# Moving the gate product and the diagonal of an expert step from ScalarE to VectorE, and the expert choice from pieces between steps to one piece, in a two-layer streaming encoder

## The chip, the core and the metric

The kernel runs on one core of one Trainium2 chip. The metric is the device time in microseconds of one execution; lower is better. Everything is float32. The kernel is written per engine: each engine has its own program, and the programs meet only at semaphores.

## The reference

One step of a two-layer encoder over 256 prompt frames and 32 frames of a running stream (D = 1024). Layer 0 mixes with gated DeltaNet and RG-LRU heads, layer 1 with differential attention (8 heads, 512 cached keys for the stream). Behind each mixer stands the part that the change is about, a product-key mixture of single-neuron experts:

```python
def block(xb):                                   # 8 heads, top 16 of 128 x 128 experts
    qry = (xb @ w_query).reshape(n, 8, 2, 128)
    sc = einsum('thpd,pnd->thpn', qry, sub_keys)
    s1, i1 = top_k(sc[:, :, 0], 16)
    s2, i2 = top_k(sc[:, :, 1], 16)
    top_s, sel = top_k(s1[..., :, None] + s2[..., None, :], 16)   # over 256 candidates
    idx = (i1 * 128 + i2) at sel
    gate = softmax(top_s)
    act = gelu(einsum('thed,td->the', u_emb[idx], xb))
    return einsum('the,thed->td', gate * act, v_emb[idx])
```

Every token reads 128 rows of `u_emb` and 128 of `v_emb` per layer, 8 KB for each pair. The outputs are the frames after a last RMS norm and the new states and caches.

## The kernel before

**Tokens and units.** The tokens lie in three tiles of 128 partitions: two of the prompt, and one that holds the 32 stream frames four times, so that each copy takes a quarter of their experts. The table `UNITS` lists six units of work, three per layer: stream tile (32 steps), first prompt tile (128), second prompt tile (128). That makes 576 steps, numbered `m`.

**A step** is one expert for each of 128 partitions:

- GpSimd (POOL) issues an indirect DMA that gathers one row of U and V, 8 KB, into each partition of slot `m % 8` of `UV` (1 MB). It waits for TensorE to release the slot, and it stages the indices of 8 steps at a time (`gather`, L512, L519).
- VectorE forms the dot product of U with the normed token in one instruction with an accumulator, into `dots` (`step`, L1161; the trace shows it as a custom instruction and an accumulator read).
- ScalarE takes the gelu (L721), multiplies it by the gate (L723, `cf`), and scales a stacked 64-wide identity by it into `DG` (L725). Once in 16 steps it copies the 16 gates into `gst` (L717).
- TensorE multiplies V by that diagonal and adds in PSUM banks 6 and 7 (L1536, four matmuls of 64x64 by 512, eight records in the trace), and releases the slot.

**The order of the work** is written out by hand, alike on each engine. `Steps.upto(m)` runs steps up to `m`, `Steps.loop` runs 8 passes of 16 steps in a hardware loop. Steps 0 to 32 (unit 0) run beside the last picks of layer 0; steps 32 to 160 are the first loop, steps 448 to 576 the second. The steps between, 160 to 448, stand among the mixer work of layer 1, by the table `PLAN`: so many steps ahead of each weight block, head or query block (`PACE`; 2.5 steps for each query block of the first part, 2 in the second). TensorE runs its steps two later than the others there (`PE_LAG = 2`). SyncE streams the weights, 512 KB a block, through four slots.

**A pick** (`pick`, L1111 on) is VectorE's choice of one head's 16 experts for one tile: maxima, indices and replacements over 2 x 128 scores, 256 candidate sums, the same over these, and index arithmetic. In the query stages of layer 1 picks stand in one piece between batches of steps. In the first loop each pass makes one pick of the second prompt tile's experts of layer 0 (`pick_tile1`), and there it is cut by hand: `pause()` runs one step between any two groups of its instructions.

**Waits inside an engine.** A `Chain` counts an engine's own instructions; `settle` waits for all added so far, `link` adds one and settles.

Of the kernel before, what the change touches and what calls it, by code (L numbers as in the profile page):

```python
# [26 lines left out]
NKEY = 128  # L27
PH = 8
WSLOTS = 4
UVS = 8  # L30
# [41 lines left out]
def build(nc, T):  # L72
# [6 lines left out]
    with ExitStack() as ctx:  # L79
# [82 lines left out]
        a = Arena()  # L162
# [86 lines left out]
        cf = sb("cf", [128, 8])  # L249
# [40 lines left out]
        class Steps:  # L290
# [20 lines left out]
            def loop(self, m0, n, first=None):  # L311
                assert m0 == self.m
                self.edge("begin")
                with self.eng.Fori(0, n) as i:
                    todo = iter(range(16))

                    def one():
                        self.step(m0 + next(todo), i)
                    if first is not None:
                        first(i, one)  # L320
                    for c in todo:
                        self.step(m0 + c, i)
                self.m += 16 * n
                self.edge("end")
# [219 lines left out]
        def _(eng):  # L544
# [166 lines left out]
            def step(m, i=None):  # L711

                c, o = m % 16, m % UVS
                if c == 0:
                    q = max(k for k in range(6) if UNITS[k][2] <= m)
                    g0 = UNITS[q][0] + m - UNITS[q][2]
                    s.activation(gst[:, :], gate[:, g0:g0 + 16] if i is None else gate[:, bass.ds(i * 16 + g0, 16)],  # L717
                                 ACT.Copy).then_inc(S("gates"), 1)
                    eng.wait_ge(S("gates"), m // 16 + 1 if i is None else i + (m // 16 + 1))
                eng.wait_ge(S("dots"), at(i, m + 1))  # L720
                s.activation(gl[:, o:o + 1], dots[:, o:o + 1], ACT.Gelu_apprx_tanh).then_inc(S("gelu"), 1)  # L721
                eng.wait_ge(S("gelu"), at(i, m + 1))
                s.activation(cf[:, o:o + 1], gl[:, o:o + 1], ACT.Copy, scale=gst[:, c:c + 1]).then_inc(S("coef"), 1)  # L723
                eng.wait_ge(S("coef"), at(i, m + 1))
                s.activation(DG[:, o, :], I64[:, :], ACT.Copy, scale=cf[:, o:o + 1]).then_inc(S("diag"), 1)  # L725
                if c == 15:
                    eng.wait_ge(S("diag"), at(i, m + 1))

            def begin(q):

                eng.wait_ge(S("gate_ok"), q + 1)

            run = Steps(eng, step, begin)
# [127 lines left out]
        def _(eng):  # L861
# [232 lines left out]
            def top16(n, src, tmp, val, ind, pause):  # L1094
# [12 lines left out]
                pause()  # L1107
# [3 lines left out]
                pause()  # L1111

            def pick(sc, idx_to, gate_to, pause=lambda: None):

                top16(2, lambda c: sc[:, c, :], lambda c: tm[:, c, :], lambda c: pv_[:, c, :], lambda c: pi[:, c, :],
                      pause)
# [4 lines left out]
                top16(1, lambda i: flat, lambda i: candt, lambda i: tv, lambda i: sel, pause)  # L1121
# [5 lines left out]
                ch.add(v.tensor_tensor(hot, ab.unsqueeze(2).to_broadcast([128, 32, 16]),  # L1127
                                       iota16[:, :].unsqueeze(1).to_broadcast([128, 32, 16]), ALU.is_equal))
                pause()
                ch.settle()  # L1130
                h4 = hot.rearrange("p (c k) n -> p c k n", c=2)
                ch.add(v.tensor_tensor(h4, h4, pi.unsqueeze(2).to_broadcast([128, 2, 16, 16]), ALU.mult))  # L1132
                pause()
                ch.settle()
                ch.add(v.tensor_reduce(i12, hot, AX.X, ALU.add))  # L1135
                pause()
                ch.settle()
# [3 lines left out]
            def gate_of(q):  # L1141
# [11 lines left out]
                v.tensor_tensor(gt, gt, top.to_broadcast([128, nh, 16]), ALU.mult).then_inc(S("gate_ok"), 1)  # L1153

            def step(m, i=None):

                q = max(k for k in range(6) if UNITS[k][2] <= m)
                xt, sl = UNITS[q][1], m % UVS
# [3 lines left out]
                                       ALU.mult, ALU.add, dots[:, sl:sl + 1]).then_inc(S("dots"), 1)  # L1162

# [54 lines left out]
            def pick_tile1(i, pause):  # L1218

                ch.loop()  # L1220
                ch.add(v.tensor_copy(rows.rearrange("p a b -> p (a b)"),
                                     SC1.rearrange("p a b -> p (a b)")[:, bass.ds(i * 2 * NKEY, 2 * NKEY)]))
                pause()
                ch.settle()
                pick(rows, idx[:, bass.ds(i * 16 + 128, 16)], gate[:, bass.ds(i * 16 + 128, 16)], pause)
# [561 lines left out]
```

## Time and profile before

| | |
|---|---|
| median of 3 runs | 2072.45 us (2071.81 to 2073.17) |
| the profiled execution | 2071.81 us, its span 2070.1 us |
| granted TensorE clock, mean | 0.81 |
| TensorE, VectorE, ScalarE, GpSimd busy | 1483.1, 1197.0, 758.4, 785.8 us |
| gathers | 604.02 MB, 71.1% of 16 DMA engines' span |
| weights and the like (SyncE's queue) | 89.98 MB, 11.5% |

The page gives busy time by engine for the whole span. The views used further on cut it by time: "windows" gives each engine's busy time in a stretch, with the granted clock, the DMA engines' share and GB/s; "timeline" lists instructions in order; "waits" adds up what an engine's instructions waited for.

### The profile page before, as it was taken

How to read it: one execution, taken by the hardware profiler on the slowest of the kernel's cores; microseconds unless marked ns; L12 is line 12 of the kernel's file. 1: busy time of each engine (PE TensorE's matmuls, PEld its weight loads, DVE VectorE, ACT ScalarE, POOL GpSimd, SP SyncE). 2: the span in 40 equal slices, each digit the busy share in tenths (PEclk: the TensorE clock that was granted, in tenths of full speed). 3: DMA queues.
4: the chain of work that ended last, by engine and by line, in shares of the span. 5: the costliest groups of instructions: out<-in, count | busy, mean ns of one | idle time of the engine just before them, and what ended most of it. 6: DMA issues, size and time to landing. Idle time of an engine off the chain costs nothing. (4 is left out here: it accounts for less than half of the span.)

```text
span 2070.1 us, 25899 instructions
## 1 busy us (share of the span) xinstructions
PE 1483.1 (72%) x8800; PEld 731.8 (35%) x8800; DVE 1197.0 (58%) x2845; ACT 758.4 (37%) x2404; POOL 785.8 (38%) x741
## 2 busy tenths in 40 slices
PE   7987889556767767986497656686776756666665
PEld 6767777211111114752264323343334421111111
DVE  3366228857667664355437976344746975544444
ACT  2242112333333334275323334234733334343342
POOL 2023101345656652234133323343433343555551
PEclk8999999768666668999698887997988977666667
DMA  4320123899999999999699977999999978999996
GB/s 150 127 82 1 42 82 129 366 394 418 422 422 421 422 415 377 416 385 415 229 391 406 418 296 292 419 418 422 407 403 419 419 308 354 422 422 421 422 421 267
DMA packets 108874, 696.59 MB, mean 337 GB/s; under 512 B 12640, under 2 KB 12768, under 8 KB 34528
## 3 DMA queue, kind: packets, MB, share of 16 engines
q0 software_dynamic: 82944, 604.02, 71.1%
q1 hardware_dynamic: 24960, 89.98, 11.5%
q8 instruction: 69, 1.13, 0.2%
q10 hardware_dynamic: 864, 1.16, 0.2%
q14 instruction: 37, 0.30, 0.0%
HBM read 690.20 MB, written 4.90 MB: 336 GB/s over the span
## 5 line engine op out<-in xcount | busy, mean ns | idle before, releaser
L1536 PE MATMUL PS<-sb_AR,sb_DG 64*64 64x512 f32 x4608 | 809.3, 806 | 425.3 <-ACT sb_DG L725 411.8
L519 POOL DMA_INDIRECT sb_AR<-in_uv,sb_idst x576 | 701.6, 1218 | 945.3 <-PE PS L1536 834.6
L1161 DVE CUSTOM_DVE_ANT_0 sb_AR<-sb_AR,sb_Hn 128x1024 f32<-128x1024 f32 x576 | 694.9, 1224 | 504.1 <-DMA sb_AR<-in_uv,sb_idst 503.5
L1536 PEld LDWEIGHTS PS<-sb_AR,sb_DG 64*64 64x64 f32 x4608 | 159.8, 162 | 970.2 <-ACT sb_DG L725 871.0
L721 ACT ACTIVATE sb_gl<-sb_dots 128x1 f32<-128x1 f32 x576 | 115.9, 201 | 759.9 <-DVE sb_dots L1161 758.5
L1341 PE MATMUL PS<-sb_hT,sb_W 128*128 128x288 f32 (+2 forms) x1664 | 310.7, 344 | 1.9 <-DMA sb_W<-in_w 1.0
L1341 PEld LDWEIGHTS PS<-sb_hT,sb_W 128*128 128x128 f32 x1664 | 258.3, 197 | 95.3 <-issue 46.8
L725 ACT ACTIVATE sb_DG<-sb_I,sb_cf 128x64 f32<-128x64 f32 x576 | 200.3, 348 | 18.8
L723 ACT ACTIVATE sb_cf<-sb_gl,sb_gst 128x1 f32<-128x1 f32 x576 | 169.7, 295 | 18.7
L1519 PEld LDWEIGHTS PS<-sb_W,sb_mixT 128*128 128x128 f32 x768 | 91.5, 200 | 17.3 <-issue 15.3
L1519 PE MATMUL PS<-sb_W,sb_mixT 128*128 128x128 f32 x768 | 94.8, 285 | 1.7 <-DVE sb_mixT L1070 1.7
L512 POOL COPY sb_idst<-sb_idx 128x8 uint32 (+1 forms) x72 | 26.9, 373 | 118.9 <-DVE sb_idx L1138 118.4
L1620 PEld LDWEIGHTS PS<-sb_W,sb_hT 128*128 128x128 f32 x384 | 48.7, 208 | 14.3 <-issue 6.6
L1620 PE MATMUL PS<-sb_W,sb_hT 128*128 128x128 f32 x384 | 51.8, 296 | 0.4 <-DMA sb_W<-in_w 0.4
L721 ACT ACT_TABLE_LOAD x36 | 46.2, 1283 | 10.6 <-DVE sb_dots L1161 9.5
L1328 PE MATMUL PS<-sb_ident,sb_Hn 128*128 128x128 f32 x96 | 22.2, 408 | 37.6 <-DVE sb_Hn L882 37.6
L1097 DVE MAX8 sb_AR<-sb_AR 128x8 f32<-128x128 f32 (+1 forms) x108 | 32.7, 331 | 26.8 <-ACT sb_AR L751 20.1
L1161 DVE DVE_READ_ACCUMULATOR2_ANT sb_dots<- 128x1 f32 x576 | 47.0, 82 | 0.0
L756 ACT ACTIVATE sb_AR<-PS 128x288 f32<-128x288 f32 (+2 forms) x48 | 15.7, 327 | 84.7 <-PE PS L1341 84.5
L1084 DVE TENSOR_TENSOR sb_X<-sb_X,PS 128x512 f32<-128x512 f32 x12 | 7.7, 684 | 64.2 <-PE PS L1519 64.2
L567 ACT ACTIVATE sb_hT<-sb_X 128x1024 f32<-128x1024 f32 x15 | 15.7, 1044 | 66.7 <-DVE sb_X L1084 59.7
L1101 DVE FIND_INDEX8 sb_AR<-sb_AR 128x8 uint32<-128x128 f32 (+1 forms) x108 | 35.6, 329 | 0.0
(321 smaller groups left out, 1201.9 us busy)
## 6 DMA issues: line engine op xcount, KB each, us to landing
sb_W<-in_w SPq DMA_DIRECT2D x144, 512.0 KB, 7.9
sb_AR<-in_uv,sb_idst POOLq DMA_INDIRECT x576, 14.8
sb_gB<-in_gains SPq DMA_DIRECT2D x7, 512.0 KB
sb_AR<-in_kc SPq DMA_DIRECT2D x2, 1024.0 KB, 11.4
sb_AR<-in_vc SPq DMA_DIRECT2D x2, 1024.0 KB, 19.3
sb_X<-in_x SPq DMA_DIRECT2D x3, 512.0 KB, 5.0
out_o_v<-sb_AR SPq DMA_DIRECT2D x1, 1536.0 KB, 17.9
out_o_y<-sb_Hn SPq DMA_DIRECT2D x3, 512.0 KB, 3.0
```

Of the source, the lines that this page charges most:

```text
L512: g.tensor_copy(idst[:, 8 * half:8 * half + 8], cols_).then_inc(S("staged"), 1)
L519: g.indirect_dma_start(UV[:, s, :], None, T[f"uv{l}"], bass.IndirectOffsetOnAxis(ap=idst[:, 8 * half + s:8 * half + s + 1], axis=0)).then_ ...
L721: s.activation(gl[:, o:o + 1], dots[:, o:o + 1], ACT.Gelu_apprx_tanh).then_inc(S("gelu"), 1)
L723: s.activation(cf[:, o:o + 1], gl[:, o:o + 1], ACT.Copy, scale=gst[:, c:c + 1]).then_inc(S("coef"), 1)
L725: s.activation(DG[:, o, :], I64[:, :], ACT.Copy, scale=cf[:, o:o + 1]).then_inc(S("diag"), 1)
L1097: ch.add(v.max(val(i)[:, 0:8], src(i)))
L1101: ch.add(v.max_index(ind(i)[:, 0:8], val(i)[:, 0:8], src(i)))
L1161: v.tensor_tensor_reduce(UV[:, sl, 0:D], UV[:, sl, 0:D], Hn[:, xt, :], 1.0, 0.0, ALU.mult, ALU.add, dots[:, sl:sl + 1]).then_inc(S("dots"), 1)
L1341: r = mm(PS[:, bank, 0:n], blkw(bb % WSLOTS, k), hT[:, k, c0:c0 + n], start=(k == 0), stop=(k == KT - 1))
L1519: r = mm(PS[:, 2 * t + j // 4, 128 * (j % 4):128 * (j % 4) + 128], mixT[:, k, 128 * t:128 * t + 128], blkw(bb % WSLOTS, k), start=(k == 0) ...
L1536: r = mm(PS[64 * h:64 * h + 64, 6 + a, :], DG[rows, sl, :], UV[rows, sl, o:o + 512], start=False, stop=False, skip_group_check=True)
L1620: r = mm(PS[:, j % 4, 128 * i:128 * i + 128], hT[:, k, c:c + 128], blkw(bb % WSLOTS, k), start=(k == 0), stop=(k == KT - 1))
```

## The change

Three things. ScalarE's step keeps only the gelu; the copy of the 16 gates and the diagonal move to VectorE, where one instruction multiplies the identity by the gelu and by the gate. For that VectorE waits for the gelu of the same step before it goes on to the next. And the pick of the first loop is no longer cut: all its instructions stand ahead of the 16 steps of a pass. The semaphores `coef` and `gate_ok` go away, the last gate instruction is now settled on VectorE itself.

```diff
@@ Steps.loop
                 with self.eng.Fori(0, n) as i:
-                    todo = iter(range(16))
-
-                    def one():
-                        self.step(m0 + next(todo), i)
                     if first is not None:
-                        first(i, one)
-                    for c in todo:
+                        first(i)
+                    for c in range(16):
                         self.step(m0 + c, i)
@@ scalar
             def step(m, i=None):
-                c, o = m % 16, m % UVS
-                if c == 0:
-                    q = max(k for k in range(6) if UNITS[k][2] <= m)
-                    g0 = UNITS[q][0] + m - UNITS[q][2]
-                    s.activation(gst[:, :], gate[:, g0:g0 + 16] if i is None else gate[:, bass.ds(i * 16 + g0, 16)],
-                                 ACT.Copy).then_inc(S("gates"), 1)
-                    eng.wait_ge(S("gates"), m // 16 + 1 if i is None else i + (m // 16 + 1))
                 eng.wait_ge(S("dots"), at(i, m + 1))
+                o = m % UVS
                 s.activation(gl[:, o:o + 1], dots[:, o:o + 1], ACT.Gelu_apprx_tanh).then_inc(S("gelu"), 1)
-                eng.wait_ge(S("gelu"), at(i, m + 1))
-                s.activation(cf[:, o:o + 1], gl[:, o:o + 1], ACT.Copy, scale=gst[:, c:c + 1]).then_inc(S("coef"), 1)
-                eng.wait_ge(S("coef"), at(i, m + 1))
-                s.activation(DG[:, o, :], I64[:, :], ACT.Copy, scale=cf[:, o:o + 1]).then_inc(S("diag"), 1)
-                if c == 15:
-                    eng.wait_ge(S("diag"), at(i, m + 1))
-
-            def begin(q):
-                eng.wait_ge(S("gate_ok"), q + 1)
-            run = Steps(eng, step, begin)
+            run = Steps(eng, step)
@@ vector, in top16 and pick (six such places)
-                pause()
                 ch.settle()
@@ vector, gate_of
-                v.tensor_tensor(gt, gt, top.to_broadcast([128, nh, 16]), ALU.mult).then_inc(S("gate_ok"), 1)
+                ch.link(v.tensor_tensor(gt, gt, top.to_broadcast([128, nh, 16]), ALU.mult))
@@ vector
             def step(m, i=None):
                 q = max(k for k in range(6) if UNITS[k][2] <= m)
-                xt, sl = UNITS[q][1], m % UVS
+                c0, xt, m0, _ = UNITS[q]
+                c, sl = m % 16, m % UVS
+                if c == 0:
+                    g0 = c0 + m - m0
+                    v.tensor_copy(gst[:, :], gate[:, g0:g0 + 16] if i is None else gate[:, bass.ds(i * 16 + g0, 16)])\
+                        .then_inc(S("gates"), 1)
+                    eng.wait_ge(S("gates"), m // 16 + 1 if i is None else i + (m // 16 + 1))
                 landed = 16 * (m // UVS + 1)
                 eng.wait_ge(S(f"uv_in{sl}"), landed if i is None else i * 32 + landed)
                 v.tensor_tensor_reduce(UV[:, sl, 0:D], UV[:, sl, 0:D], Hn[:, xt, :], 1.0, 0.0,
                                        ALU.mult, ALU.add, dots[:, sl:sl + 1]).then_inc(S("dots"), 1)
+                eng.wait_ge(S("gelu"), at(i, m + 1))
+                v.tensor_scalar(DG[:, sl, :], I64[:, :], gl[:, sl:sl + 1], gst[:, c:c + 1],
+                                ALU.mult, ALU.mult).then_inc(S("diag"), 1)
+                if c == 15:
+                    eng.wait_ge(S("diag"), at(i, m + 1))
@@ vector, pick_tile1
-            def pick_tile1(i, pause):
+            def pick_tile1(i):
                 ch.loop()
-                ch.add(v.tensor_copy(rows.rearrange("p a b -> p (a b)"),
-                                     SC1.rearrange("p a b -> p (a b)")[:, bass.ds(i * 2 * NKEY, 2 * NKEY)]))
-                pause()
-                ch.settle()
-                pick(rows, idx[:, bass.ds(i * 16 + 128, 16)], gate[:, bass.ds(i * 16 + 128, 16)], pause)
+                ch.link(v.tensor_copy(rows.rearrange("p a b -> p (a b)"),
+                                      SC1.rearrange("p a b -> p (a b)")[:, bass.ds(i * 2 * NKEY, 2 * NKEY)]))
+                pick(rows, idx[:, bass.ds(i * 16 + 128, 16)], gate[:, bass.ds(i * 16 + 128, 16)])
                 ch.loop_end()
```

## Rows read from the trace of the kernel before

**Rows 1.** The page: part 1, and ScalarE's table loads in part 5.
```profile
PE 1483.1 (72%) x8800; PEld 731.8 (35%) x8800; DVE 1197.0 (58%) x2845; ACT 758.4 (37%) x2404; POOL 785.8 (38%) x741
...
L721 ACT ACT_TABLE_LOAD x36 | 46.2, 1283 | 10.6 <-DVE sb_dots L1161 9.5
```

**Rows 2.** Windows, all engines: PE, PEld, DVE, ACT, POOL busy, clock, DMA share, GB/s.
```profile
1120.60:1209.60 89.00, 64.28 (x424) 34.42 (x424) 82.33 (x253) 32.40 (x121) 31.13 (x29) 0.85 0.96 394
1595.90:1665.50 69.60, 50.77 (x356) 28.92 (x356) 67.33 (x210) 23.40 (x92) 22.52 (x24) 0.87 1.01 416
```

**Rows 3.** Windows of line L1161 alone: VectorE busy (instructions), clock, DMA share, GB/s.
```profile
1120.60:1209.60 89.00, 35.21 (x60) 0.85 0.96 394
1244.30:1263.00 18.70, 9.33 (x16) 0.63 0.43 168
1595.90:1665.50 69.60, 27.93 (x48) 0.87 1.01 416
...
470.00:770.00 300.00, 151.66 (x246) 0.67 1.01 421
1750.00:2050.00 300.00, 148.40 (x241) 0.68 1.01 419
```

**Rows 4.** Timeline in the first loop: start, duration, instruction, idle before it and releaser.
```profile
570.87 1.23 DVE L1161 CUSTOM_DVE_ANT_0 sb_AR<-sb_AR,sb_Hn 128x1024 f32<-128x1024 f32 x1 [1.24 <-DMA sb_AR<-in_uv,sb_idst]
...
572.14 0.20 ACT L721 ACTIVATE sb_gl<-sb_dots 128x1 f32<-128x1 f32 x1 [1.57 <-DVE sb_dots L1161]
572.37 0.29 ACT L723 ACTIVATE sb_cf<-sb_gl,sb_gst 128x1 f32<-128x1 f32 x1
572.70 0.35 ACT L725 ACTIVATE sb_DG<-sb_I,sb_cf 128x64 f32<-128x64 f32 x1
...
573.36 1.22 DVE L1161 CUSTOM_DVE_ANT_0 sb_AR<-sb_AR,sb_Hn 128x1024 f32<-128x1024 f32 x1 [1.26 <-DMA sb_AR<-in_uv,sb_idst]
```

**Rows 5.** Waits of VectorE from 470 to 770: us in total, times, longest.
```profile
DVE sb_AR L1161 <- DMA sb_AR<-in_uv,sb_idst: 90.2, 112, 1.3
```

**Rows 6.** Waits of VectorE from 1120.6 to 1209.6.
```profile
DVE sb_AR L1161 <- DMA sb_AR<-in_uv,sb_idst: 4.0, 5, 1.4
```

**Rows 7.** Timeline of VectorE: a dot, an unbroken pick's start, the next dot.
```profile
389.65 1.22 DVE L1161 CUSTOM_DVE_ANT_0 sb_AR<-sb_AR,sb_Hn 128x1024 f32<-128x1024 f32 x1
390.80 0.08 DVE L1161 DVE_READ_ACCUMULATOR2_ANT sb_dots<- 128x1 f32 x1
...
399.14 1.21 DVE L1161 CUSTOM_DVE_ANT_0 sb_AR<-sb_AR,sb_Hn 128x1024 f32<-128x1024 f32 x1
```

**Rows 8.** One line's instructions: duration in ns, min/median/max, first and last start.
```profile
L1123 DVE COPY sb_gate<-sb_AR x36: 167/174/403, 313.4 to 1679.5; 128x16 f32<-128x16 f32 x28, 128x16 f32 x8
...
L1266 DVE TENSOR_SCALAR sb_AR<-sb_AR,sb_la x16: 277/344/493, 902.3 to 1494.6; 128x128 f32<-128x128 f32 x8, 128x256 f32<-128x256 f32 x8
...
L519 POOL DMA_INDIRECT sb_AR<-in_uv,sb_idst x576: 932/940/1994, 355.1 to 2036.3; - x192
```

**Rows 9.** Waits of all engines over the whole span.
```profile
PEld PS L1536 <- ACT sb_DG L725: 871.0, 401, 13.5
...
ACT sb_gl L721 <- DVE sb_dots L1161: 758.5, 437, 18.2
```

**Rows 10.** Timeline of GpSimd behind a pick and a gate.
```profile
430.24 1.41 POOL L519 DMA_INDIRECT sb_AR<-in_uv,sb_idst  x1 [12.64 <-PE PS L1536]
```

**Rows 11.** Timeline of VectorE in the two query stages of layer 1.
```profile
1214.35 0.49 DVE L1097 MAX8 sb_AR<-sb_AR 128x8 f32<-128x128 f32 x2 [4.67 <-ACT sb_AR L749]
...
1608.81 1.25 DVE L1161 CUSTOM_DVE_ANT_0 sb_AR<-sb_AR,sb_Hn 128x1024 f32<-128x1024 f32 x1
...
1621.87 1.22 DVE L1161 CUSTOM_DVE_ANT_0 sb_AR<-sb_AR,sb_Hn 128x1024 f32<-128x1024 f32 x1
```

**Rows 12.** Timeline: the maximum of two successive attention heads on VectorE.
```profile
911.43 0.42 DVE L1257 TENSOR_REDUCE sb_la<-PS 128x2 f32<-128x256 f32 x1 [1.32 <-PE PS L1631]
...
916.49 0.42 DVE L1257 TENSOR_REDUCE sb_la<-PS 128x2 f32<-128x256 f32 x1 [1.32 <-PE PS L1631]
```

More of the change, by code:

```diff
@@ L248, in build @@
         gl = sb("gl", [128, 8])
-        cf = sb("cf", [128, 8])
         gst = sb("gst", [128, 16])
@@ L1092, in _, with top16 @@
             norm(1)
-            def top16(n, src, tmp, val, ind, pause):
+            def top16(n, src, tmp, val, ind):
                 for i in range(n):
                     ch.add(v.max(val(i)[:, 0:8], src(i)))
-                pause()
                 ch.settle()
@@ L1106, in top16 @@
                     ch.add(v.max(val(i)[:, 8:16], tmp(i)))
-                pause()
                 ch.settle()
@@ L1110, in top16, with pick @@
                     ch.add(v.max_index(ind(i)[:, 8:16], val(i)[:, 8:16], tmp(i)))
[L1111 to L1116, printed above, removed]
+            def pick(sc, idx_to, gate_to):
+                top16(2, lambda c: sc[:, c, :], lambda c: tm[:, c, :], lambda c: pv_[:, c, :], lambda c: pi[:, c, :])
                 ch.settle()
@@ L1120, in pick @@
                 flat = cand.rearrange("p a b -> p (a b)")
-                top16(1, lambda i: flat, lambda i: candt, lambda i: tv, lambda i: sel, pause)
+                top16(1, lambda i: flat, lambda i: candt, lambda i: tv, lambda i: sel)
                 ch.settle()
@@ L1126, in pick @@
                 ch.link(v.tensor_scalar(ab[:, 16:32], sel, 15, None, ALU.bitwise_and))
-                ch.add(v.tensor_tensor(hot, ab.unsqueeze(2).to_broadcast([128, 32, 16]),
-                                       iota16[:, :].unsqueeze(1).to_broadcast([128, 32, 16]), ALU.is_equal))
-                pause()
-                ch.settle()
+                ch.link(v.tensor_tensor(hot, ab.unsqueeze(2).to_broadcast([128, 32, 16]),
+                                        iota16[:, :].unsqueeze(1).to_broadcast([128, 32, 16]), ALU.is_equal))
                 h4 = hot.rearrange("p (c k) n -> p c k n", c=2)
[L1132 to L1137, printed above, removed]
+                ch.link(v.tensor_tensor(h4, h4, pi.unsqueeze(2).to_broadcast([128, 2, 16, 16]), ALU.mult))
+                ch.link(v.tensor_reduce(i12, hot, AX.X, ALU.add))
                 v.scalar_tensor_tensor(out=idx_to, in0=i12[:, 0:16], scalar=float(NKEY), in1=i12[:, 16:32],
@@ L1216, in picks @@
                     tile1(7)
-            def pick_tile1(i, pause):
+            def pick_tile1(i):
                 ch.loop()
-                ch.add(v.tensor_copy(rows.rearrange("p a b -> p (a b)"),
-                                     SC1.rearrange("p a b -> p (a b)")[:, bass.ds(i * 2 * NKEY, 2 * NKEY)]))
-                pause()
-                ch.settle()
-                pick(rows, idx[:, bass.ds(i * 16 + 128, 16)], gate[:, bass.ds(i * 16 + 128, 16)], pause)
+                ch.link(v.tensor_copy(rows.rearrange("p a b -> p (a b)"),
+                                      SC1.rearrange("p a b -> p (a b)")[:, bass.ds(i * 2 * NKEY, 2 * NKEY)]))
+                pick(rows, idx[:, bass.ds(i * 16 + 128, 16)], gate[:, bass.ds(i * 16 + 128, 16)])
                 ch.loop_end()
```

## The prediction

> **What bounds the kernel now.** I read the page first. No engine is near its span's length: VectorE (DVE) 58%, TensorE (PE) 72%, ScalarE (ACT) 37% [rows 1]. Next came the windows, with the DMA share beside each engine's busy time. They split the span into two kinds of stretch. In the two hardware loops (windows 470 to 770 and 1750 to 2050) the DMA engines are at 1.01 and move 421 and 419 GB/s [rows 3]: a step (one gathered slot) costs what its gather costs, 2.49 us from one dot product to the next [rows 4], and everything else waits. In the query stages of layer 1 (the picks of which lie between steps) VectorE is busy 9.2 of 10 us (82.33 of 89.00) and 9.7 of 10 (67.33 of 69.60) [rows 2], while DMA is at 0.96 and 1.01. There the queue of VectorE sets the pace together with DMA, and it is VectorE's list of work that this change makes longer. The list of waits says the same: in the first loop's window VectorE waited 90.2 us for gathers [rows 5], in the first query stage 4.0 us [rows 6], in the second not at all (that answer has no line).
>
> **One step, before and after.** In the loop [rows 4] the dot starts at 570.87, ScalarE's gelu at 572.14 (1.27 later) and lasts 0.20, the gate product 0.29, the diagonal 0.35, and then TensorE may start. VectorE is free as soon as the dot is through: unheld, the next instruction starts 1.15 us behind a dot (389.65 to 390.80 [rows 7]).
>
> After the change VectorE issues dot, waits for that dot's gelu, then forms the diagonal, and only then may start the next dot. Worked out: 1.27 to the start of the gelu, 0.20 for it, 0.03 until a waiting engine starts (gelu 572.14 to gate product 572.37 is 0.23) gives 1.50 to the start of the diagonal. No VectorE row of before has its shape. The nearest are a 128x16 copy at 0.17 and the tensor_scalars of 128 and 256 columns with a pointer scalar, 0.28 at the least and 0.34 in the middle [rows 8]; 64 columns lie between, so I take 0.25 and, since an independent instruction starts a little before the one ahead ends (the dot lasts 1.22, the next starts at 1.15), 0.20 until the next dot. Sum 1.70 us, so each step holds VectorE 0.55 us longer than back to back dots. Bounds: 0.12 and 0.45 in place of 0.20 (half the short row; the longest of the 128x16 copies, 403 ns, plus a little), so 0.47 to 0.80 per step. Every 16 steps there is also the copy of 16 gates (0.17) and one wait for the last diagonal, about 0.4 in all.
>
> What ScalarE sheds, 0.29 + 0.35 and their gaps per step, is 576 x 0.64 = 369 us of busy time, but it is worth next to nothing: ScalarE is waiting, not late. It waited 758.5 us for dots in all [rows 9]. The chain from dot to TensorE gets shorter by about 0.4 us, which can only show where a stalled pipe restarts.
>
> **The loops.** VectorE had 90.2 us of waits in the 300 us of the first loop's window, with 246/2 = 123 dots (each leaves two instructions) [rows 3, 5]: 0.73 us a step to spare, 11.7 per pass of 16. The change takes 16 x 0.55 + 0.4 = 9.2 of it. It fits with 2.5 us to spare, and pays nothing; DMA still sets 2.49 a step. Now the pick. Before it was cut in pieces between steps; now it stands in one piece at the head of a pass, 8.34 us as where it was already unbroken (390.80 to 399.14) [rows 7]. Behind it on VectorE's queue stand the dots, and behind these gelu, TensorE, the release of slots and POOL's gathers. Eight slots hold 8 x 2.49 = 19.9 us of transfers. From the last dot before a pick to the first gather after it: 1.5 + 8.3 + 1.7 + at most 2.49 for TensorE's step (it keeps up with the loop) + up to 2.0 for POOL's gather [rows 8], near 16 us, under 19.9. The trace has a like event, a pick and a gate in one piece: POOL stood 12.64 us for TensorE ahead of its gather at 430.24 [rows 10], and the slots in flight carried the DMA engines over most of it. So both loops: 0, with the first one close to the edge. The second has no pick.
>
> **First query stage (1120 to 1257).** [Rows 3] has 60 instructions, 30 dots, from 1120.6 to 1209.6, in six batches of five with unbroken picks between. 30 x 0.55 = 16.5. Off go the 4.0 us of waits for gathers, which a later dot no longer meets [rows 6], and the last batch (2.75), behind which VectorE already waits 4.67 us for scores [rows 11]. With two gate copies that is +10.6. Eight more dots lie in 1244.3 to 1263.0, where DMA is at 0.43 and two picks and a gate stand beside them [rows 3]: 8 x 0.55 = +4.4. Together +15.
>
> **Second query stage (1596 to 1666).** 48 instructions, 24 dots [rows 3], no wait for gathers; the period of four dots and a pick is 1608.81 to 1621.87, 13.06 us [rows 11]. It becomes 13.06 + 2.2 = 15.3. DMA needs 4 x 2.49 and two weight blocks (512 KB each, 1.2 us at 421 GB/s) in it, 12.4, so VectorE alone is the bound: 24 x 0.55 = +13.
>
> **Attention heads.** First pass: one head every 5.06 us (911.43 to 916.49) [rows 12], with two of ScalarE's table loads of 1.28 in it [rows 1]. After: smax, then table load, exps and the copy of the transposed block, table load, gelu, diagonal, dot, gelu, diagonal, about 5.5. That is an estimate from the durations in [rows 1, 4, 12], +0.4 on each of ten heads, but the delay sits in slots that have landed, and the stage behind was waiting for DMA; I keep +3 for heads and sample part together (0 to 8). **Start of the layer:** two batches of eight steps between unbroken picks, 8 x 0.55 = 4.4 later into the second one, less the shorter restart: +3 (0 to 5). Projection blocks and norms, DMA-bound or TensorE-bound: +1.
>
> **Sum.** 15 + 13 + 3 + 3 + 1 = 35 on the profiled execution's own 2071.8 us (its span is 2070.1; the median of the runs shown is 2072.45, 0.6 above it, less than the error of any term here). Forecast 2107 us.
>
> **Rivals.** (1) *The loops join in.* If a step costs VectorE 0.15 us more than I think, 1.85, the spare 2.5 us a pass are gone, and beyond that each 0.1 costs 1.6 us in each of 8 passes. At 2.0 us a step: loops 8 x 2.3 = +18, query stages 62 dots x 0.85 - 6.4 = +46, the small terms doubled +14: about 2150. For it: VectorE and POOL seem to get in each other's way. A gather's issue is 940 ns in the middle but up to 1994, and a 128x16 copy on VectorE 174 in the middle, 403 at most [rows 8]. Against it: these are the rare ones on VectorE's side, and +0.2 on some of the steps is not +0.3 on all. The Trainium skill's page "SBUF — State Buffer", section "SBUF: two separate sides", says that VectorE and GpSimd share a port pair as an exclusive lock, which fp32 SBUF-to-SBUF instructions with one source take in a two-port mode, and that a gather issued from GpSimd cannot write descriptors meanwhile; the new diagonal would be such an instruction, once in each step. By that page the cost falls on both engines, and the time would be that of this rival.
>
> (2) *Lockstep with ScalarE.* VectorE's step now waits for ScalarE's queue, which in projection stages waits for TensorE's blocks. If that costs 1 us in each of the 48 + 16 blocks, +64 on top: 2170. Against it: DMA needs 2.49 + 1.2 = 3.7 us or more per block there, and TensorE runs two steps behind, so that what a block needs was made before.
>
> (3) *Nothing shows.* If the query stages are held by DMA after all (1.01 in the second) the added work disappears in waits: 2072. Against it: VectorE's empty list of waits there.
>
> (4) *Faster, the other side.* TensorE's weight loads waited 871.0 us for ScalarE's diagonal [rows 9]. If the shorter chain, 0.4 us at each of some 20 restarts after a pick or stall, came off the end and VectorE's batches did not sit on the path: 20 x 0.4 = 8, so 2064. It decides only if VectorE's added 0.55 is under 0.1 a step.
>
> **Chances.** Forecast with its own spread (2086 to 2125) 0.64; (1) 0.17; (2) 0.06; (3) 0.07; (4) 0.06. A change under 0.2% (4 us) is about what a measurement of this kernel cannot tell from none. Faster 0.06, same 0.07, slower 0.87. The low end is that of the forecast (0.47 a step and the small terms at nothing: 62 x 0.47 - 6.4 = 23, and 9 off for what else may lie beside other work, 2086); the high end takes in case (1) with a few microseconds of spread, 2160. Cases (2) to (4), 0.19, are left out. The likeliest case alone is 2086 to 2125: 62 x 0.80 - 6.4 = 43 and 11 of small terms at the top.
>
> **What the changed profile would show.** Dot to dot in batches 1.70 in place of 1.15; a diagonal on VectorE of 0.2 to 0.3; in the query stages a period of 15.3 for four steps and a pick, and about 17 for five, with DMA under 1.0; in the first loop one unbroken pick per pass and DMA still 1.01; in both loops the time of a pass unchanged; ScalarE under 400 us busy. Wrong if DMA drops in the first loop (then case 1), if projection blocks take longer (case 2), or if batches still show dots 1.15 apart.

## The result: slower by 3.3%

The changed kernel takes 2140.44 us (median of 4 runs, 2138.54 to 2144.16), the kernel before in the same comparison 2072.48 us (2071.81 to 2073.17). The ratio is 1.0331, with a 95% interval of 1.0312 to 1.0348: +68 us, where +35 was forecast. The profiled execution of the changed kernel took 2133.76 us, 6.7 under its median, while that of before lies 0.7 under its own. What follows is worked out on the two profiled executions (+62), so some 6 us of the medians' difference stay outside of it.

The page of the changed kernel. VectorE (DVE) goes from 1197.0 to 1394.4 us busy, ScalarE (ACT) from 758.4 to 378.3; GpSimd's idle time for TensorE grows by 166 us from the 834.6 of before. The columns are: instructions, busy time and mean ns, idle time before them and its releaser. Against the new line L1138 stand the diagonals that VectorE now makes, with 237.2 us of waits for gelu.

```profile
PE 1449.8 (68%) x8800; PEld 718.3 (34%) x8800; DVE 1394.4 (65%) x3457; ACT 378.3 (18%) x1208; POOL 719.8 (34%) x741
...
L514 POOL DMA_INDIRECT sb_AR<-in_uv,sb_idst x576 | 630.6, 1095 | 1084.2 <-PE PS L1513 1000.5
L1135 DVE CUSTOM_DVE_ANT_0 sb_AR<-sb_AR,sb_Hn 128x1024 f32<-128x1024 f32 x576 | 706.2, 1226 | 171.5 <-DMA sb_AR<-in_uv,sb_idst 167.7
L1138 DVE TENSOR_SCALAR sb_DG<-sb_I,sb_gl,sb_gst 128x64 f32<-128x64 f32 x576 | 222.1, 386 | 237.2 <-ACT sb_gl L710 237.2
L710 ACT ACTIVATE sb_gl<-sb_dots 128x1 f32<-128x1 f32 x576 | 116.7, 203 | 1245.7 <-DVE sb_dots L1135 1245.3
```

Windows of the changed kernel, columns as in [rows 2]: the same 30 dots of the first query stage of layer 1 (101.6 us for 89.0, +12.6), the same 24 of the second (82.9 for 69.6, +13.3), and the 300 us of the first loop. Their 361, 354 and 387 GB/s answer to 394, 416 and 421 of before [rows 2, 3]: the transfers now have gaps in all three.

```profile
1155.80:1257.40 101.60, 70.03 (x437) 35.73 (x438) 90.98 (x282) 14.21 (x62) 29.87 (x31) 0.80 0.91 361
1648.00:1730.90 82.90, 56.12 (x360) 29.79 (x361) 74.36 (x233) 9.16 (x45) 21.60 (x24) 0.82 0.90 354
470.00:770.00 300.00, 147.68 (x896) 26.77 (x896) 230.02 (x585) 22.72 (x112) 137.46 (x126) 0.76 0.95 387
```

Timeline of VectorE in the second query stage, answering to [rows 11]. A dot starts at 1648.02, its diagonal 1.50 later behind a wait of 0.27 for gelu, and the next dot 0.23 behind the start of that. So dots stand 1.73 apart, for 1.15 before. Four steps and a pick take 15.23 us (1648.02 to 1663.25), for 13.06. The third diagonal lasts 0.55 by its record and not 0.31, and yet the next dot follows 0.23 after its start like the others.

```profile
1648.02 1.22 DVE L1135 CUSTOM_DVE_ANT_0 sb_AR<-sb_AR,sb_Hn 128x1024 f32<-128x1024 f32 x1
1649.52 0.31 DVE L1138 TENSOR_SCALAR sb_DG<-sb_I,sb_gl,sb_gst 128x64 f32<-128x64 f32 x1 [0.27 <-ACT sb_gl L710]
1649.75 1.22 DVE L1135 CUSTOM_DVE_ANT_0 sb_AR<-sb_AR,sb_Hn 128x1024 f32<-128x1024 f32 x1
...
1652.97 0.55 DVE L1138 TENSOR_SCALAR sb_DG<-sb_I,sb_gl,sb_gst 128x64 f32<-128x64 f32 x1 [0.27 <-ACT sb_gl L710]
1653.20 1.22 DVE L1135 CUSTOM_DVE_ANT_0 sb_AR<-sb_AR,sb_Hn 128x1024 f32<-128x1024 f32 x1
...
1663.25 1.22 DVE L1135 CUSTOM_DVE_ANT_0 sb_AR<-sb_AR,sb_Hn 128x1024 f32<-128x1024 f32 x1
```

Timeline of one pass of the first loop in the changed kernel: the last dot of a pass, its diagonal, the start of the pick (the copy of two score rows), the last gather that GpSimd (POOL) still issues, the first dot behind the pick, and the first gather for which TensorE has freed a slot again.

```profile
630.54 1.22 DVE L1135 CUSTOM_DVE_ANT_0 sb_AR<-sb_AR,sb_Hn 128x1024 f32<-128x1024 f32 x1 [0.68 <-DMA sb_AR<-in_uv,sb_idst]
...
632.05 0.31 DVE L1138 TENSOR_SCALAR sb_DG<-sb_I,sb_gl,sb_gst 128x64 f32<-128x64 f32 x1 [0.27 <-ACT sb_gl L710]
...
633.02 0.29 DVE L1200 COPY sb_AR<-sb_AR 128x256 f32 x1 [0.66 <-DVE sb_DG L1138]
...
635.23 0.94 POOL L514 DMA_INDIRECT sb_AR<-in_uv,sb_idst  x1 [1.56 <-PE PS L1513]
...
643.68 1.23 DVE L1135 CUSTOM_DVE_ANT_0 sb_AR<-sb_AR,sb_Hn 128x1024 f32<-128x1024 f32 x1 [0.18 <-DVE sb_gst L1130]
...
648.37 0.96 POOL L514 DMA_INDIRECT sb_AR<-in_uv,sb_idst  x1 [12.01 <-PE PS L1513]
```

And the windows around that gather, where the last two columns (DMA share, GB/s) are the ones to read. The transfers run full until 648, then fall to 0.41, and move 291 and 332 GB/s in the next four microseconds. Against 421 GB/s, 257 + 130 + 89 = 476 GB/s are missing over 2 us each, which is 2.3 us of transfers. This is once in each pass.

```profile
646.00:648.00 2.00, 2.00 (x12) 0.31 (x8) 1.73 (x4) 0.20 (x1) 0.00 (x0) 0.50 1.00 418
648.00:650.00 2.00, 2.00 (x16) 0.31 (x8) 1.73 (x4) 0.20 (x1) 0.96 (x1) 0.50 0.41 164
650.00:652.00 2.00, 1.71 (x16) 0.21 (x8) 1.55 (x5) 0.35 (x2) 1.48 (x2) 0.97 0.92 291
652.00:654.00 2.00, 1.09 (x8) 0.21 (x8) 1.64 (x4) 0.26 (x2) 1.70 (x2) 1.00 0.95 332
```

To see where the 62 us come from, I compare the time at which TensorE starts the same slot in the two traces (slot 24, 160, 186 and so on, at the ends of the stages), and take the growth of the difference over each stage. The stages end where the table `PLAN` has them: the start at slot 24, the first loop at 160, heads and sample part from 186 to 226 and from 346 to 376, query stages from 246 to 291 and from 396 to 428, the rest is what lies between and behind. The first loop gives +23, of which 7 with the first pick; the two query stages +12 and +12; the attention heads with the sample part +13 (10 in the first pass of the layer, 3 in the second); everything else +2.

### The profile page after: what moved, and what is told of

Read it like the earlier page. It is cut to its first block and busy times, and to the rows that moved or that the text cites. A ratio compares the mean times of both kernels' runs of the same rounds, so it can differ in the third digit from the quotient of the medians.

```text
span 2132.0 us, 25568 instructions
## 1 busy us (share of the span) xinstructions
PE 1449.8 (68%) x8800; PEld 718.3 (34%) x8800; DVE 1394.4 (65%) x3457; ACT 378.3 (18%) x1208; POOL 719.8 (34%) x741
## 5 line engine op out<-in xcount | busy, mean ns | idle before, releaser
L1513 PE MATMUL PS<-sb_AR,sb_DG 64*64 64x512 f32 x4608 | 780.7, 779 | 514.4 <-DVE sb_DG L1138 499.3
L514 POOL DMA_INDIRECT sb_AR<-in_uv,sb_idst x576 | 630.6, 1095 | 1084.2 <-PE PS L1513 1000.5
L1135 DVE CUSTOM_DVE_ANT_0 sb_AR<-sb_AR,sb_Hn 128x1024 f32<-128x1024 f32 x576 | 706.2, 1226 | 171.5 <-DMA sb_AR<-in_uv,sb_idst 167.7
L1513 PEld LDWEIGHTS PS<-sb_AR,sb_DG 64*64 64x64 f32 x4608 | 150.2, 158 | 1037.0 <-DVE sb_DG L1138 956.4
L1138 DVE TENSOR_SCALAR sb_DG<-sb_I,sb_gl,sb_gst 128x64 f32<-128x64 f32 x576 | 222.1, 386 | 237.2 <-ACT sb_gl L710 237.2
L507 POOL COPY sb_idst<-sb_idx 128x8 uint32 (+1 forms) x72 | 32.2, 448 | 118.6 <-DVE sb_idx L1106 118.1
L1076 DVE MAX8 sb_AR<-sb_AR 128x8 f32<-128x128 f32 (+1 forms) x108 | 32.8, 334 | 25.1 <-ACT sb_AR L730 20.1
L1083 DVE MAX8 sb_AR<-sb_AR 128x8 f32<-128x128 f32 (+1 forms) x108 | 33.0, 333 | 4.1
L1079 DVE FIND_INDEX8 sb_AR<-sb_AR 128x8 uint32<-128x128 f32 (+1 forms) x108 | 35.6, 330 | 0.0
L1086 DVE FIND_INDEX8 sb_AR<-sb_AR 128x8 uint32<-128x128 f32 (+1 forms) x108 | 34.7, 329 | 0.0
L1080 DVE MATCH_REPLACE8 sb_AR<-sb_AR 128x128 f32<-128x128 f32 (+1 forms) x108 | 34.6, 320 | 0.0
```

Source lines behind the costliest of these rows:

```text
L514: g.indirect_dma_start(UV[:, s, :], None, T[f"uv{l}"], bass.IndirectOffsetOnAxis(ap=idst[:, 8 * half + s:8 * half + s + 1], axis=0)).then_ ...
L1135: v.tensor_tensor_reduce(UV[:, sl, 0:D], UV[:, sl, 0:D], Hn[:, xt, :], 1.0, 0.0, ALU.mult, ALU.add, dots[:, sl:sl + 1]).then_inc(S("dots"), 1)
L1138: v.tensor_scalar(DG[:, sl, :], I64[:, :], gl[:, sl:sl + 1], gst[:, c:c + 1], ALU.mult, ALU.mult).then_inc(S("diag"), 1)
L1513: r = mm(PS[64 * h:64 * h + 64, 6 + a, :], DG[rows, sl, :], UV[rows, sl, o:o + 512], start=False, stop=False, skip_group_check=True)
```

## The experiments

All ratios are to the kernel before, run on the same chip. The table of stages at the end of this section is worked out as above, from the one profiled execution of each. Its entries are good to some 3 or 4 us, by e2, whose loop gains 1 us, and e3, whose loop loses 4, though the later passes of both are as long as those of before. The profiled executions of e5, e7 and e10 took 2134.5, 2156.9 and 2097.5 us, 5 to 7 above their medians, and their sums in the table are high by as much; that of e6 took 2087.0, 4 under its median.

**e1, the unbroken pick alone.** On the kernel before:

```
-                        first(i, one)
+                        first(i, lambda: None)
```

> The kernel before with one part of the change alone: the pick in the first loop is unbroken; ScalarE still makes coefficient and diagonal. First theory (the unbroken pick drains the eight slots): in the changed kernel the first new gather of a pass comes 17.8 us after the last dot, and a pass grows from 39.8 to 42.2 us. Here no diagonal stands between that dot and the pick, and the pick is about 10.3 us long, so the first gather should come about 16 us after the last dot; a pass grows by 0.3 to 1.8 us, the kernel is 2 to 15 us over the kernel before (about 2080), all of it inside the first loop, and the transfers' share dips once in each pass. Second theory (the loop loses because each step of VectorE is 1.73 us instead of 1.15, and the pick costs nothing): 2072, within 2 us of before.

Measured: 2092.1 us, ratio 1.0096 (1.0076 to 1.0115). All of it is in the first loop (+26 in the table, against small gains elsewhere). The first gather comes 16.5 us after the last dot, as expected, but a pass takes 41.75 us where before had 39.88, and the first pick costs another 11. So the mechanism is the one expected, and the price is above the range given. The second theory falls: here the steps are those of before, and the loop loses as much as in the changed kernel.

**e2, the diagonal on VectorE alone.** The changed kernel's steps of ScalarE and VectorE, with the pick of the first loop still in pieces between steps:

```
                     if first is not None:
-                        first(i)
-                    for c in range(16):
+                        first(i, one)
+                    for c in todo:
```

> The kernel before with the other part alone: VectorE waits for gelu and makes the diagonal, and the first loop's pick stays in pieces between the steps. First theory (the drain by the unbroken pick is all of the first loop's loss of 23 us): the first loop ends as early as before, the query stages (about +26 us) and the attention heads with the sample part (about +10 to +13) keep their loss, 2108 to 2114 (about 2111). Second theory (the longer step makes the first loop's loss): the loop keeps its 23 us and the kernel stays at 2130 to 2140.

Measured: 2115.9 us, ratio 1.0205 (1.0181 to 1.0229), 2 us above the range of the first theory and 14 under the second's. The loop's loss is gone with steps that are as long as in the changed kernel. Its window, DMA share and GB/s last, is that of before again:

```profile
470.00:770.00 300.00, 205.95 (x988) 33.58 (x984) 242.39 (x638) 24.94 (x123) 141.43 (x135) 0.67 1.01 421
```

What is left is 25 us in the query stages and 11 in heads and sample part. By the medians e1 and e2 add up to 59 us of the 68, by the ratios to 62.

**e3, the pick cut once in the changed kernel.**

```
                 top16(2, lambda c: sc[:, c, :], lambda c: tm[:, c, :], lambda c: pv_[:, c, :], lambda c: pi[:, c, :])
                 ch.settle()
+                halfway()          # in the first loop: steps 0 to 7 of the pass; steps 8 to 15 behind the pick
```

> The changed kernel with the first loop's pick cut once, after the top 16 of the two score rows, with eight steps in the gap. First theory (drain): the longest stretch without a step falls from about 12.5 us to under 8 us, the slots no longer run out, and the first loop's 23 us come back: 2115 to 2123 (about 2119), transfers' share above 0.99 in that loop. Second theory (price of the step): the loop's steps are as they were, 2136 to 2142.

Measured: 2121.1 us, ratio 1.0230 (1.0213 to 1.0247), 19 us under the changed kernel and in the range of the first theory. The first gather comes 11.55 us after the last dot, and a pass takes 39.9 us. In the steady passes one cut gives back what twelve pauses gave.

**e4, the wait for gelu alone.** On the kernel before, ScalarE still makes coefficient and diagonal:

```
+                if m % 16:
+                    eng.wait_ge(S("gelu"), at(i, m))
                 v.tensor_tensor_reduce(UV[:, sl, 0:D], UV[:, sl, 0:D], Hn[:, xt, :], 1.0, 0.0,
```

> The kernel before, ScalarE still makes coefficient and diagonal, the pick is in pieces; added is only that VectorE waits for the gelu of a step before the dot of the next. It splits the longer step (0.58 us, 1.73 over 1.15) into the wait on ScalarE and the diagonal on VectorE. First theory (half of it is the trip to ScalarE and back): dots 1.45 to 1.55 us apart in the query stages, so 54 steps and the heads lose half to two thirds of what the change lost there: 2087 to 2102 (about 2093), first loop unchanged. Second theory (the diagonal on VectorE, by its length or by a conflict with GpSimd over the port, is what costs): under 2080.

Measured: 2110.1 us, ratio 1.0179 (1.0162 to 1.0196), outside both. Dots stand 1.61 apart instead of 1.45 to 1.55:

```profile
1624.40 1.23 DVE L1163 CUSTOM_DVE_ANT_0 sb_AR<-sb_AR,sb_Hn 128x1024 f32<-128x1024 f32 x1
1626.02 1.23 DVE L1163 CUSTOM_DVE_ANT_0 sb_AR<-sb_AR,sb_Hn 128x1024 f32<-128x1024 f32 x1 [0.38 <-ACT sb_gl L721]
```

The query stages lose 14 us (25 in e2), since the last dot of a batch meets no wait here and VectorE makes no diagonal; the heads and sample part lose 10, nearly all that they lose with the diagonal on VectorE. The stall in the heads comes with the wait on ScalarE's queue, without any diagonal on VectorE. (Once that wait is there, more work behind it costs too: see e8.)

**e5 and e6, the diagonal behind the next dot.** In the changed kernel (e5), and in the one with the pick in pieces (e6), VectorE forms the diagonal of a step after the dot of the next, so that gelu runs under a dot:

```
-                eng.wait_ge(S("gelu"), at(i, m + 1))
-                v.tensor_scalar(DG[:, sl, :], ...).then_inc(S("diag"), 1)
+                if late:
+                    diagonal(late.pop(), i)
+                late.append(m)
                 if c == 15:
+                    diagonal(late.pop(), i)
                     eng.wait_ge(S("diag"), at(i, m + 1))
```

`diagonal(m, i)` is the wait and the tensor_scalar of old; at the end of a batch outside of the loops the last one is made at once.

> The changed kernel, but VectorE makes the diagonal of a step after the dot of the next one (the last of a batch right behind its own dot), so that gelu runs under a dot; the first loop's pick stays unbroken. Theory A (each of trip and diagonal costs VectorE its own time: dot 1.15, diagonal 0.37, trip 0.21 to 0.46): dots 1.52 us apart inside a batch instead of 1.73, four steps of a query period gain 0.6 us, 8 to 12 us in all outside the loop: 2126 to 2134; the loop keeps its 22 us. Theory B (only the trip to ScalarE costs, since waiting without the diagonal lost almost as much as waiting with it): 2110 to 2120.

Measured e5: 2129.1 us, ratio 1.0265 (1.0237 to 1.0293). The total is in the range of theory A, but its sum isn't: outside of the loop it gained 13 us (39 to 26 in the table), and the loop lost 14 more. Behind the pick the first diagonal now waits for a second dot; the first gather comes at 18.75 us and a pass takes 43.6 us.

> The same order (diagonal behind the next dot) in the kernel whose first loop's pick is in pieces; ran at 2116 without it. Theory A: 2102 to 2110 (about 2105), first loop as in the kernel before. Theory B: 2085 to 2098. In both the first loop is bound by the transfers and costs nothing.

Measured e6: 2091.0 us, ratio 1.0090 (1.0064 to 1.0116), 25 us under e2 and in the range of theory B. Of its reason only half holds: the trip is the larger part, but the diagonal isn't free. Timeline of VectorE in the second query stage: two dots 1.14 apart, two diagonals (one line), the next dot 1.73 behind the second.

```profile
1619.45 1.22 DVE L1167 CUSTOM_DVE_ANT_0 sb_AR<-sb_AR,sb_Hn 128x1024 f32<-128x1024 f32 x1
...
1620.59 1.22 DVE L1167 CUSTOM_DVE_ANT_0 sb_AR<-sb_AR,sb_Hn 128x1024 f32<-128x1024 f32 x1
...
1621.74 0.67 DVE L1148 TENSOR_SCALAR sb_DG<-sb_I,sb_gl,sb_gst 128x64 f32<-128x64 f32 x2
...
1622.32 1.22 DVE L1167 CUSTOM_DVE_ANT_0 sb_AR<-sb_AR,sb_Hn 128x1024 f32<-128x1024 f32 x1
```

Two steps cost 2.87 us instead of 3.46. In the first pass's heads and sample part VectorE waits for gelu as follows, the changed kernel first and e6 behind it (us in total, times, longest); what the heads and the sample part had lost is gone.

```profile
DVE sb_DG L1138 <- ACT sb_gl L710: 19.9, 40, 3.3
```

```profile
DVE sb_DG L1148 <- ACT sb_gl L719: 2.2, 1, 2.2
```

**e7, a longer pick in the changed kernel.** The copy at its head is made four times:

```
+                for _ in range(4):
                     ch.link(v.tensor_copy(rows.rearrange("p a b -> p (a b)"), ...
```

> The changed kernel with the first loop's pick made longer: its first operation, the copy of the two score rows, is made four times instead of once (3 times 0.97 plus 0.12 us, about 3.2 us more). Drain theory: at 17.8 us from last dot to first gather the slots are already empty, so each of the eight passes grows by all of it: 42.2 to 45.4 us, 2160 to 2170 (about 2166). Rival (the loop's loss is in the price of the steps, and the pick still has cover): under 2150.

Measured: 2149.7 us, ratio 1.0368 (1.0341 to 1.0396), 9 us over the changed kernel. The expectation missed because I had taken 0.97 us, which is mostly the wait ahead of the copy, for the copy: a copy and its gap are 0.45 us. Three of them are 1.4, the first gather comes 1.35 later (19.18 for 17.83), and a pass takes 43.67 for 42.22, 1.45 more. At its true size the dose is paid one for one, as the drain theory has it; the total fell under the rival's limit of 2150 by that mistake, not by cover.

**e8, each diagonal twice.** On e2:

```
+                v.tensor_scalar(DX[:, sl, :], I64[:, :], gl[:, sl:sl + 1], gst[:, c:c + 1], ALU.mult, ALU.mult)
                 v.tensor_scalar(DG[:, sl, :], I64[:, :], gl[:, sl:sl + 1], gst[:, c:c + 1],
```

> The kernel in which VectorE makes the diagonal with the first loop's pick in pieces (2116), and makes each diagonal once more into a spare buffer. Theory A (VectorE is what ends last in the query stages, so a diagonal costs its own 0.31 to 0.37 us there, and nothing in either loop): 54 steps give 17 to 20 us and the attention heads up to 5: 2133 to 2142. Theory B (the diagonal is hidden and only the trip costs): 2114 to 2122.

Measured: 2152.3 us, ratio 1.0384 (1.0344 to 1.0424), 36 us over e2; above theory A, and theory B falls. The spare diagonal takes 0.22 us of VectorE's step (1.95 for 1.73):

```profile
1690.47 0.32 DVE L1155 TENSOR_SCALAR sb_DX<-sb_I,sb_gl,sb_gst 128x64 f32<-128x64 f32 x1 [0.27 <-ACT sb_gl L716]
1690.70 0.31 DVE L1157 TENSOR_SCALAR sb_DG<-sb_I,sb_gl,sb_gst 128x64 f32<-128x64 f32 x1
1690.92 1.22 DVE L1152 CUSTOM_DVE_ANT_0 sb_AR<-sb_AR,sb_Hn 128x1024 f32<-128x1024 f32 x1
```

Against e2 it is paid in the query stages (+13, for 77 steps, some of them held by transfers), in the heads and the sample part (+11 for 70 steps), and at the start (+7). The loop's column is 4 us higher, which is what the table can be wrong by, and its passes take 39.7 us, no more than those of before.

**e9, the pick cut once in the kernel before.** On the kernel before, `one()` makes eight steps at its fifth call and none at the others.

> The kernel before (ScalarE makes coefficient and diagonal), but the first loop's pick is cut once, after the top 16 of the two score rows, with eight steps in the gap, instead of into pieces between the steps. Drain theory, by what the runs so far show (first gather 16.5 us after the last dot: 41.6 us a pass; 11.6 us: 39.9 us, no loss): the first gather comes about 10 us after the last dot, the loop costs nothing, 2068 to 2078. Rival (it is the order of pieces and steps that keeps the loop at its rate, and any long piece costs in proportion): half of what the whole pick cost, 2080 to 2084.

Measured: 2078.3 us, ratio 1.0020 (1.0010 to 1.0029); the kernel before had 2073.8 here. That is 0.3 above the range of the drain theory and under the rival's. A pass takes 40.0 us, so in the steady passes one cut is as good as twelve. The 4 us are in the loop's column, and the first pick is the only place left for them: 3 us there by the finer cut of the stages.

**e10, one trip fewer in e6.**

```
-                    run.upto(PLAN[ps, kind, j])
+                    run.upto(PLAN[ps, kind, j], kind == 'q' and j % 2 == 0 and j < 16)   # True: keep the last diagonal for later
```

> The best version so far with VectorE's diagonal (2091: diagonal behind the next dot, pick in pieces), but in the query stages the last diagonal of the first batch of a period (2 steps) is left to the next batch (3 steps) and not made at once, so that one wait for gelu fewer is met in each period. If a diagonal costs 0.22 us where it lies behind a dot and the trip to ScalarE 0.36 us where it is met: 11 periods with one trip fewer, 3 to 5 us: 2084 to 2090, and the kernel before stays ahead. If the trip was not what the longer step cost: 2090 to 2092.

Measured: 2091.1 us, ratio 1.0075 (1.0055 to 1.0095), the same as e6 within its interval, where 3 to 5 us less were expected. The number is that of the alternative, but not for its reason, as e6 shows the trip to cost. Dots of a batch are now 1.14, 1.37, 1.37 and 1.37 apart (e6: 1.14, 1.73, 1.14, 1.37), which shortens a full period by 0.13 us only: the wait that is saved had already covered one diagonal. 0.23 per step is the floor of this order, and the kernel before stays ahead.

Growth of the difference to before, in us, by stage. "Pass" is the mean of six passes of the first loop, from the second on, and "gather" the time from the last dot of a pass to the gather that ends the longest gap between gathers, where it follows a pick.

```
                          start  loop 1  heads+sample  queries  rest   sum   gather   pass
before                                                                        -      39.88
changed                     1      23        13          24       1     62   17.83   42.22
e1 pick whole              -2      26        -4           0       1     20   16.54   41.75
e2 diagonal, pieces         4      -1        11          25       2     42    -      39.2
e3 pick in halves           3       4        13          25       4     48   11.55   39.93
e4 wait only, pieces        3       4        10          14       6     37    -      39.9
e5 lag, pick whole          2      37         1          15       8     63   18.75   43.57
e6 lag, pieces              2      -1        -3          17       2     16    -      39.9
e7 pick longer              7      37        13          27       3     86   19.18   43.67
e8 diagonal twice          10       3        22          38       4     78    -      39.7
e9 before, halves          -1       6        -2           1       1      4    9.66   40.0
e10 lag merged              3       2        -1          14       9     26    -      39.9
```

## Why the prediction was right in direction and short by half

**The step.** As worked out: diagonal 1.50 behind the dot (1.50), next dot 0.23 behind it (0.20), dots 1.73 apart (1.70). The diagonal's record lasts 0.31, not 0.25, of which 0.23 is seen by the next dot. Of the 0.58 us that a step grew by, 0.35 pass until the diagonal starts (1.50 for the 1.15 at which an unheld instruction would), and 0.23 from there to the next dot. e4 and e8 have each part by itself: 0.46 if VectorE only waits, 0.22 for one diagonal more. The first is longer there, because the dot behind the wait starts 1.61 after the last and the diagonal 1.50; why, no run shows.

**The query stages.** The windows of 30 and 24 dots grew by 12.6 and 13.3, for 12.5 and 13.2 worked out (30 x 0.55 - 4.0, and 24 x 0.55). By the ends of the stages it is +12 in each. The end of the first, slot 291, lies among the eight steps (slots 288 to 295) for which +4.4 was booked; at slot 298, behind them, the stage has grown by 13.9, for the 15 of the forecast. Behind the second, 2.4 come back by slot 448. A period of four steps and a pick is 15.23 (15.3). Together 24 for 28, with DMA under 1.0 as said. This is the part that VectorE's list of work decides, and the empty list of waits showed it.

**Attention heads and sample part, forecast +3, measured +13.** A head takes 5.53 us (below), and about 5.5 was worked out, for 5.06 before. The failed step is the one behind it: ten heads at +0.4 were cut to 3 because the slots had landed. The delay of each head lies ahead of the next head's maximum on VectorE's queue, with TensorE's transposes behind it, so none was hidden: slots 186 to 206, the ten heads of the first pass, grew by 7. The sample part stood in the forecast's name without a term of its own and gave 3 more, and the second pass of the layer, which was not counted at all, another 3. e4 (the wait without the work) and e6 (the work, with hardly any wait) give 10 and -3 us here.

```profile
939.18 0.42 DVE L1234 TENSOR_REDUCE sb_la<-PS 128x2 f32<-128x256 f32 x1
...
942.75 0.31 DVE L1138 TENSOR_SCALAR sb_DG<-sb_I,sb_gl,sb_gst 128x64 f32<-128x64 f32 x1 [1.11 <-ACT sb_gl L710]
...
944.71 0.42 DVE L1234 TENSOR_REDUCE sb_la<-PS 128x2 f32<-128x256 f32 x1
```

**The first loop, forecast 0, measured +23.** The failed step is "near 16 us, under 19.9": both numbers missed, towards each other. On the one side, the 16 had 2.0 in it for the gather's own issue; up to the start of the gather it is 14.0, and 17.8 was measured. That time is 1.51 to the diagonal, 0.97 to the pick's first copy (wait for the last diagonal of a pass, not in my sum), 10.66 from there to the next dot (8.34 was taken from a pick without the row copy, the copy of the gates and the semaphore that each link clears in a loop), and 4.69 from that dot to the gather (1.7 + 2.49 in my sum), 17.8 in all. On the other side, the slots in flight ran out at about 648.7, 18.2 us after the last dot. At 2.49 us a slot that is 7.3 slots, so part of the eight had moved before that dot. And a gather that is issued at 648.37 moves hardly anything before 650 (share 0.15 from 649 to 650). So the comparison that I made (gather under 19.9) should have been "gather plus its own way to the first bytes, under 18.2", and it fails by some 1.3 us (17.8 + 1.7 against 18.2). The rest of the 2.3 us a pass is the slow return to full rate in the windows above. The sum is no sharp limit: with e1's 16.5 it comes out even (16.5 + 1.7), and e1 loses 1.9 us a pass all the same. By the runs the loss sets in between 11.6 us (39.9 a pass) and 16.5 us (41.75), and above 17.8 it is about one for one (17.83: 42.22; 19.18: 43.67); e5, whose order of diagonals is another, lies 0.4 above that line (18.75: 43.57).

The first pick came on top and cost 7 to 11 us. VectorE first moves the results of the unit before (L1148 and L1152, each behind a wait for TensorE), so the pick starts 9.6 us after the last dot and not 2.5, and the first gather comes after 24.9 us. The windows of the changed kernel show what the transfers do meanwhile (last two columns):

```profile
472.00:476.00 4.00, 0.00 (x0) 0.00 (x0) 3.04 (x8) 0.20 (x1) 0.00 (x0) 0.50 0.09 39
476.00:480.00 4.00, 3.67 (x20) 0.82 (x24) 3.46 (x8) 0.41 (x2) 0.85 (x1) 0.57 0.00 0
```

That is not rival 1, although its mark (DMA under 1.0 in the first loop) is what the profile shows. Rival 1 put the loss into a longer step, 1.85 or more; the step is 1.73, and e2 has the same step with DMA at 1.01. The trace also had a warning that I read the wrong way: behind the 12.64 us in which GpSimd stood still before 430.24 [rows 10], the DMA share was 0.23 in the next two microseconds (window of the kernel before). I wrote that the slots "carried the DMA engines over most of it", and took most for all.

```profile
430.00:432.00 2.00, 2.00 (x16) 0.74 (x12) 2.00 (x5) 1.43 (x5) 1.46 (x2) 0.50 0.23 86
```

The other rivals: VectorE isn't held in the projection blocks (2 us with the norms, rival 2 wants 64); the query stages show their full price, so rival 3 falls; and no stage of the table is below zero for the changed kernel, so nothing shows of a gain from the shorter chain (rival 4). The second loop keeps its time, as said, and ScalarE is 378.3 us busy (under 400).

**The lock of the port.** 163 of the 576 diagonals last over 0.4 us (0.55 mostly, by the records), all of them beside the issue of a gather; 153 more lie beside one and keep their 0.31. Where nothing else holds it, the next dot starts 0.23 us behind the start of either kind. The gathers of the changed kernel take 1095 ns in the mean for 1218 before, those beside a diagonal 1203 and the others 963. So whatever the two do to each other costs VectorE no step here. The Trainium skill's page "SBUF — State Buffer", section "SBUF: two separate sides", lets only one of VectorE's two-port instructions and GpSimd's have the pair, and blocks the other until it is through. By that, a diagonal that meets a gather of 0.94 us would hold up the next dot, and the trace shows 0.24 us in a record's length and nothing in the steps. Here the measurement decides; whether this diagonal runs in a two-port mode at all, no run shows.

**Sum.** Forecast 15 + 13 + 3 + 3 + 1 = 35. Measured 12 + 12 + 13 + 1 + 1 + 23 = 62: the loop's term at 0 is 23 of the 27 missing, the heads' term 10, and the query stages and the start give back 6. The 6 us from there to the medians' difference (68) belong to no stage: the profiled execution lies 6.7 us under its median.

No version with the diagonal on VectorE came under the kernel before; the best (e6, e10) stays 0.8 to 0.9% above it.

## What to carry to other kernels

When an engine stops to wait for a helper inside a chain that it paces, look up what else is behind the wait on its queue: the trip (0.35 us of the step's 0.58, and 0.46 where it came alone) cost more than the work moved (0.23), and the waits were longest where the helper was busy with something else (0.27 us each in the query stages, 1.11 in the head shown). Putting the next independent instruction between request and use gave 25 us back. Before a stage that is bound by transfers gets one long piece of other work, measure from the last use of a buffer to the first bytes of the next transfer, not to its issue, count clears and waits in the piece, and compare that with how long the queue really lasts, with some us to spare. Here one cut in the middle was enough.

## What was not expected of the hardware

- Issue to first bytes: after a drained queue, a gather issued at 648.37 left the DMA share at 0.15 from 649 to 650, and the rate was 373 GB/s from 654 to 656, 401 in the next two and 414 from 658 on: full again 10 us after the issue. The Trainium skill's page "DMA: Bandwidth & Descriptors", section "Specifications", states about 1 us to the first byte for transfers that GpSimd issues; the trace agrees in size (share 0.68, 0.15, 0.85 in the three microseconds from 648 on), and a comparison that had held it against the slots would have come closer.
- GpSimd's gather takes 940 ns in the middle but 1218 in the mean before and 1095 after; in e1, behind the pick, where dots follow each other in 1.15 us, the first two gathers took 1.60 and 1.96 us, in the changed kernel at 1.73 us a dot 0.96 and 0.94. That may be why e1, with its first gather 1.3 us earlier, wins only 0.5 us a pass; neither this nor the cause was tested.
- TensorE's granted clock was 0.50 (its lower level, 1.2 GHz) in each of the windows from 640 to 650, behind a pick during which it had no work, and 0.97 from 650 to 652 (windows above). The four slots behind the pick took it 6.27 us together, most of it at the lower level, where one slot took 1.09 at the higher. From the start of the first to the gather of 648.37 pass 2.8 us, which is part of the 4.69 from dot to gather. The kernel before has 0.50 as well in 430 to 432 (row above).

```profile
645.56 6.27 PE L1513 MATMUL PS<-sb_AR,sb_DG 64*64 64x512 f32 x32 [11.15 <-DVE sb_DG L1138]
...
652.69 1.09 PE L1513 MATMUL PS<-sb_AR,sb_DG 64*64 64x512 f32 x8 [0.87 <-DVE sb_DG L1138]
```
